# Gates as one float32 matmul per token, a longer router, and a first norm that waits per tile of x

### What does this kernel compute?

```
def peer_channel_mixer(h, w_q, sub_keys, u, v):
    q = (hf @ w_q).reshape(n_tok, PEER_HEADS, 2, PEER_HALF)
    sub = jnp.einsum('thpc,hpkc->thpk', q, sub_keys)
    top_s, top_i = lax.top_k(sub, PEER_TOPK)
    ...
    best_s, best_pos = lax.top_k(cand_s, PEER_TOPK)
    expert_idx = jnp.take_along_axis(cand_i, best_pos, axis=-1)
    gates = jax.nn.softmax(best_s, axis=-1)
    ...
        act = jnp.einsum('cd,ced->ce', xb, u[idx])
        a = (g * jax.nn.gelu(act, approximate=False)).astype(xb.dtype)
        return jnp.einsum('ce,ced->cd', a, v[idx])
```

### Which lines change?

The diff does five things. It replaces the two fp32r matmuls of a token by one float32 matmul; `oh1` and `oh2` become float32 and the gate is no longer taken apart. It makes `oh2` per token, in one VectorE operation that compares iota with the token's column of j and multiplies by its column of gates, in place of a comparison and a product per quad. It evicts a quad with the four tokens innermost, both in the source and in the destination. It sets H from 28 to 36 in layer 0 and from 20 to 40 in layer 1, and gives layer 0 a third high half. And it lets the first norm wait for each tile of x and for the gains by themselves, and puts the first chunk's split into that norm, ahead of the copies of the turned banks. Hunks that only drop the counters of what is gone are left out.

```diff
@@ -219,9 +219,9 @@
         c = self.chunks + k
-        products, per = used
         act.wait_ge(self.raw_landed[c % RAW], 16 * (c // RAW + 1))
         if k >= self.slots[0]:
+            products, per = used
             act.wait_ge(products.sem, products.base + (k + 1 - self.slots[0]) * per)
@@ -261,17 +261,17 @@
-        landed = self.counter("setup_landed")
+        gains_landed = self.counter("gains_landed")
+        self.x_landed = [self.counter(f"x_landed{tile}") for tile in CONV.tiles]
...
                 for tile in CONV.tiles:
-                    sp.dma_start(self.x(tile), a["x"][tile * P:(tile + 1) * P, :]).then_inc(landed.sem, 16)
-                sp.dma_start(self.gains[:], a["gains"].rearrange("g p k -> p g k")).then_inc(landed.sem, 16)
+                    sp.dma_start(self.x(tile), a["x"][tile * P:(tile + 1) * P, :]).then_inc(self.x_landed[tile].sem, 16)
+                sp.dma_start(self.gains[:], a["gains"].rearrange("g p k -> p g k")).then_inc(gains_landed.sem, 16)
                 self.load_first(sp, 0, first_src)
-                sp.wait_ge(landed.sem, 16 * (CONV.n + 1))
@@ -327,6 +326,8 @@ norm, ScalarE
                         for m, tile in enumerate(tiles):
+                            if first:
+                                act.wait_ge(self.x_landed[tile].sem, 16)
...
+                    if first:
+                        self.split_hi(act, None, 0)
+                        act.wait_ge(self.counter("gains_landed").sem, 16)
                     for k in range(DK):
                         act.wait_ge(turned.sem, turned.base + k + 1)
@@ -348,6 +352,9 @@ norm, VectorE
+                    if first:
+                        self.split_lo(dve, 0)
+                        dve.wait_ge(self.counter("gains_landed").sem, 16)
                     for k in range(DK):
                         dve.wait_ge(hi_done.sem, hi_done.base + k + 1)
@@ -716,13 +723,13 @@
-        H = 20 if span.by_rows else 28
+        H = 40 if span.by_rows else 36
...
-        slots = (3, 3) if span.by_rows else (2, 2)
+        slots = (3, 3) if span.by_rows else (3, 2)
@@ -757,33 +764,27 @@
-            g_parts = t("gate_parts_t", [P, 2, room], F32R)
...
-            oh1 = t("hot1", [P, OHS, QUAD, P], F32R)
-            oh2 = t("hot2", [P, OHS, QUAD, 2, P], F32R)
+            oh1 = t("hot1", [P, OHS, QUAD, P])
+            oh2 = t("hot2", [P, OHS, QUAD, P])
...
-                return of_group[:, :, at:at + QUAD].rearrange("p i t -> p t i")
+                return of_group[:, :, at:at + QUAD]
@@ -880,7 +881,7 @@
-                            act.activation(quad_gates(q), quad_bank[q % QBANKS][:].rearrange("p (t i) -> p t i", t=QUAD),
+                            act.activation(quad_gates(q), quad_bank[q % QBANKS][:].rearrange("p (t i) -> p i t", t=QUAD),
                                            ACT.Copy).then_inc(quad_out.sem, 1)
@@ -903,7 +904,6 @@
-                    act.activation(g_parts[:, 0, :], qbank[2], ACT.Copy).then_inc(rounded.sem, 1)
@@ -961,9 +961,7 @@
-                    dve.wait_ge(rounded.sem, rounded.base + 1)
-                    dve.tensor_tensor(g_parts[:, 1, :], turned[:, 2, :], g_parts[:, 0, :].bitcast(F32), ALU.subtract).then_inc(g_lo_n.sem, 1)
-                    dve.wait_ge(g_lo_n.sem, g_lo_n.base + 1)
+                    dve.wait_ge(turned_out.sem, turned_out.base + 3)
@@ -974,13 +972,13 @@
-                            dve.wait_ge(hot2.sem, hot2.base + q - 1)
-                            dve.tensor_tensor(match[q % 2], iota4, row(1, q), ALU.is_equal).then_inc(matched.sem, 1)
                         for q in quads_of(j):
-                            dve.wait_ge(matched.sem, matched.base + q + 1)
                             dve.wait_ge(quad.sem, quad.base + q + 1 - OHS)
-                            dve.tensor_tensor(oh2[:, q % OHS], match[q % 2].unsqueeze(2).to_broadcast([P, QUAD, 2, P]), gate_rows(q),
-                                              ALU.mult).then_inc(hot2.sem, 1)
+                            for r in range(QUAD):
+                                t2 = q * QUAD + r
+                                placed = dve.tensor_scalar(oh2[:, q % OHS, r, :], self.iota[:], turned[:, 1, t2:t2 + 1],
+                                                           turned[:, 2, t2:t2 + 1], ALU.is_equal, ALU.mult)
+                            placed.then_inc(hot2.sem, 1)
@@ -1034,8 +1032,7 @@
-                                pe.matmul(token, oh1[:, q % OHS, r, :], oh2[:, q % OHS, r, 0, :], start=True, stop=False)
-                                last = pe.matmul(token, oh1[:, q % OHS, r, :], oh2[:, q % OHS, r, 1, :], start=False, stop=True)
+                                last = pe.matmul(token, oh1[:, q % OHS, r, :], oh2[:, q % OHS, r, :], start=True, stop=True)
@@ -1276,7 +1273,9 @@
-            self.norm("c", 0, h_hi, h_lo, CONV)
+            self.begin(0, True, ctx, "first")
+            self.norm("c", 0, h_hi, h_lo, CONV, first=True)
+            self.end()
```

More of the change, by code:

```diff
@@ L290, in setup @@
         const.base += 4
-        landed.base += 16 * (CONV.n + 1)
     def rsqrt_steps(self, dve, root_ready, v, y, t):
@@ L303, in rsqrt_steps, with norm @@
         ch.link(dve, dve.tensor_tensor(y, y, t, ALU.mult))
-    def norm(self, tag, gain, h_hi, h_lo, span, xn=None, made=False):
+    def norm(self, tag, gain, h_hi, h_lo, span, xn=None, made=False, first=False):
         nc = self.nc
@@ L740, in expert_acts @@
         ring_sem = [c(f"ring_stored{r}") for r in range(RING)]
[L741 to L744, removed]
+        routed, exped, gated, turned_n, turned_out = (
+            c(n) for n in ("routed", "gate_exp", "gated", "pick_turned", "pick_out"))
+        located, absed, hot1_act, hot1_dve, hot2, quad, quad_out = (
+            c(n) for n in ("places_located", "abs_ready", "hot1_ready_act", "hot1_ready_dve", "hot2_ready",
                            "quad_done", "quad_out"))
@@ L765, in expert_acts @@
             gt = sub[:].rearrange("p (i t) -> p i t", t=W) if span.by_rows else sub[:].rearrange("p (r i t) -> p r i t", r=2, t=GT)
-            oh1 = t("hot1", [P, OHS, QUAD, P], F32R)
-            oh2 = t("hot2", [P, OHS, QUAD, 2, P], F32R)
+            oh1 = t("hot1", [P, OHS, QUAD, P])
+            oh2 = t("hot2", [P, OHS, QUAD, P])
             spare = spare[:].rearrange("p s c -> p (s c)").rearrange("p (n r k) -> p n r k", n=4, k=P)
-            away, match = [spare[:, n] for n in (0, 1)], [spare[:, n] for n in (2, 3)]
+            away = [spare[:, n] for n in (0, 1)]
             iota4 = self.iota[:].unsqueeze(1).to_broadcast([P, QUAD, P])
@@ L776, in row @@
                 return turned[:, n, q * QUAD:(q + 1) * QUAD].unsqueeze(2).to_broadcast([P, QUAD, P])
-            def gate_rows(q):
-                of_quad = g_parts[:, :, q * QUAD:(q + 1) * QUAD].bitcast(F32).rearrange("p a r -> p r a")
-                return of_quad.unsqueeze(3).to_broadcast([P, QUAD, 2, P])
             def quad_gates(q):
@@ L1063, in expert_acts @@
                          *((ring_sem[r], 16 * len(range(r, stores, RING))) for r in range(RING)), (rows_ready, turned_fours), (four_turned, turned_fours),
-                         (routed, 1), (exped, 1), (gated, 1), (turned_n, 3), (turned_out, 3), (rounded, 1), (g_lo_n, 1),
-                         (located, groups), (absed, pairs), (hot1_act, pairs), (hot1_dve, pairs), (matched, nq), (hot2, nq),
+                         (routed, 1), (exped, 1), (gated, 1), (turned_n, 3), (turned_out, 3),
+                         (located, groups), (absed, pairs), (hot1_act, pairs), (hot1_dve, pairs), (hot2, nq),
                          (quad, nq), (quad_out, nq),
```

### Where does the old version spend its time?

One profiled execution on the slowest core, in us unless ns is written; L12 is line 12 of the kernel. 1 busy time (PEld: TensorE's weight loads), 2 busy tenths in 40 slices (PEclk: granted clock), 3 DMA queues, 4 the chain that ended last, 5 costly groups with the idle time before them and its releaser, 6 DMA issues. The chain is left out here.

```text
span 2210.3 us, 27836 instructions; the slowest of 8 cores (2184.5 to 2210.3 us)
## 1 busy us (share of the span) xinstructions
PE 1929.4 (87%) x11108; PEld 1760.5 (80%) x11108; DVE 1443.2 (65%) x2091; ACT 1103.2 (50%) x1254; POOL 62.0 (3%) x51
## 2 busy tenths in 40 slices
PE   4977999999999994999999997787667799978886
PEld 3976999999999994999999996565555577756664
DVE  2273279898777763455555534557659999877785
ACT  3233343337777772333333323325545599856564
POOL 0000000201000000000000000000201100000000
PEclk9988988899999997999999998898999899989998
DMA  5323455565767778777777722226167789999993
GB/s 172 115 84 105 136 140 174 174 177 150 218 215 209 226 228 257 225 240 242 245 243 239 248 96 102 88 95 209 39 228 242 234 270 310 303 290 322 327 314 140
DMA packets 141568, 445.98 MB, mean 202 GB/s; under 512 B 9600, under 2 KB 97664, under 8 KB 98944
## 3 DMA queue, kind: packets, MB, share of 16 engines
q1 hardware_dynamic: 105696, 393.87, 55.9%
q10 hardware_dynamic: 35744, 50.34, 6.9%
HBM read 393.33 MB, written 50.86 MB: 201 GB/s over the span
## 5 line engine op out<-in xcount | busy, mean ns | idle before, releaser
L237 DVE TENSOR_TENSOR w_lo<-raw,w_hi 128x2048 fp32r<-128x2048 f32 x257 | 606.5, 2363 | 477.6 <-ACT w_hi L226 476.7
L226 ACT ACTIVATE w_hi<-raw 128x2048 fp32r<-128x2048 f32 x257 | 491.5, 1913 | 368.5 <-PE y L257 194.6
L255 PE MATMUL acc_pu<-h_hi_p,w_hi 128*128 128x320 f32 x1024 | 329.4, 322 | 7.0 <-DVE w_lo L237 5.7
L256 PE MATMUL acc_pu<-h_lo_p,w_hi 128*128 128x320 f32 x1024 | 326.2, 319 | 0.0
L257 PE MATMUL acc_pu<-h_hi_p,w_lo 128*128 128x320 f32 x1024 | 326.2, 319 | 0.0
L255 PE MATMUL y<-a_hi,w_hi 128*128 128x320 f32 x688 | 215.0, 312 | 29.0 <-DVE a_lo L1188 19.5
L256 PE MATMUL y<-a_lo,w_hi 128*128 128x320 f32 x688 | 214.6, 312 | 0.0
L257 PE MATMUL y<-a_hi,w_lo 128*128 128x320 f32 x688 | 214.4, 312 | 0.0
L255 PEld LDWEIGHTS acc_pu<-h_hi_p,w_hi 128*128 128x128 f32 x1024 | 203.6, 199 | 9.9 <-DVE w_lo L237 8.5
L256 PEld LDWEIGHTS acc_pu<-h_lo_p,w_hi 128*128 128x128 f32 x1024 | 203.5, 199 | 0.0
L257 PEld LDWEIGHTS acc_pu<-h_hi_p,w_lo 128*128 128x128 f32 x1024 | 203.4, 199 | 0.0
(11 more groups left out here) (348 smaller groups left out, 3933.5 us busy)
## 6 DMA issues: line engine op xcount, KB each, us to landing
raw<-in_peer_u SPq DMA_DIRECT2D x128, 1024.0 KB, 7.0
raw<-in_peer_v SPq DMA_DIRECT2D x128, 1024.0 KB, 12.4
expert_acts<-acts_ring ACTq DMA_DIRECT2D x64, 320.0 KB, 4.9
expert_gates<-sub ACTq DMA_DIRECT2D x10, 2048.0 KB, 15.2
a_raw<-expert_acts SPq DMA_DIRECT2D x15, 1280.0 KB, 8.7
a_gate<-expert_gates SPq DMA_DIRECT2D x15, 1280.0 KB, 16.0
raw<-in_peer_wq SPq DMA_DIRECT2D x16, 1024.0 KB, 8.2
raw<-in_a_w_in SPq DMA_DIRECT2D x12, 1024.0 KB, 6.8
```

Of the source, the lines that this page charges most:

```text
L226: act.activation(self.hi(k), self.raw[:, c % RAW, :], ACT.Copy).then_inc(self.hi_ready, 1)
L237: eng.tensor_tensor(self.lo(k), self.raw[:, c % RAW, :], self.hi(k).bitcast(F32), ALU.subtract).then_inc(self.lo_of[c][0], 1)
L255: pe.matmul(out, lhi, rhi, start=first, stop=False)
L256: pe.matmul(out, lhi, rlo, start=False, stop=False)
```

### What were the times without the change?

| | us |
|---|---|
| Median of 3 runs | 2218.82 (2218.23 to 2221.15) |
| The profiled execution's own time | 2212.08 |
| Its span, slowest core (core 3) | 2210.3 |
| Spans of the eight cores | 2184.5 to 2210.3 |

### Did it help?

The edit saved 1.5% of the run time.

The changed kernel takes 2187.7 us, the kernel before 2218.53 in the same set of runs: ratio 0.985, 95% interval [0.9821, 0.988], about 33 us or 1.5% faster. The prediction was 2195.0 in 2176 to 2214. The time lies inside, but it is the sum of two terms that missed on opposite sides: layer 0's activations gave far more than was written down, layer 1's less than nothing on some cores.

A forecast was written before the change was run, and what follows sets the result against it. Bounds: start waits, TensorE in layer 0's activations, VectorE and ScalarE in layer 1's. On core 3, −10.4 (start), −5.2 (layer 0) and −8.2 (layer 1) sum to −23.8, giving 2195.0 us from the median 2218.82; range 2176 to 2214.

The forecast's parts named there:

- Start: Before the first product: earlier squares and the first split moved into the norm save 10.4 us, bounds −4.3 and −11.
- Gate matmuls: Gates: one fp32 matmul per token for two fp32r ones changes nothing, 0, at most 4 us either way.
- Rows per token: Gate rows on VectorE: a pair of quads falls from 4.5 to 2.4 us, at 0.22 us an operation.
- Eviction: Quad evictions from PSUM: one follows the next after 0.54 us instead of 0.94.
- second and third rivals: Jumping PSUM read: eviction stays at 0.94 us, total −10.2 (chance 0.17); or costs 1.9 us, total +68 (0.10).
- Layer 0: Layer 0's expert activations: longer router saves 5.2 us on core 3, 14.5 on core 0; bounds −22 and +9.
- So TensorE's idle time goes: Layer 0's router over 36 chunks: VectorE's 6.0 us a chunk lies under TensorE's, leaving some 3 us idle.
- the third high half only loosens this: Layer 0's gates: TensorE's 9.8 us a chunk hides VectorE and ScalarE; the third high half was given no gain.
- First rival: Layer 0: the low clock lasts through the longer router, layer 0 +9, total −9.6, 2209.2 us; chance 0.15.
- Layer 1: Layer 1's routing and gates: 257.8 us instead of 266, −8.2; bounds −19 and +5.4.
- transfers at 3.59 pace it: 147: Layer 1's routing: transfers at 3.59 us a chunk pace 41 chunks, 147 us, plus 4 for the picks.
- Total: Whole kernel: −23.8 us on core 3, giving 2195.0 us; chance of the forecast case 0.58.

The follow-up runs named there:

- rows_old: Changed kernel with the gate rows and matmuls of the kernel before, and two high halves in layer 0; ratio 1.0003 to the kernel before.
- evict_old: Changed kernel with the old order of the eviction; layer 1's gates took 103.5 us instead of 91.2, no total ratio given.
- l1_h20: Changed kernel with layer 1's router back to 20 chunks, layer 0's kept at 36; ratio 0.9831 to the kernel before.
- l1_h24: Changed kernel with layer 1's router over 24 chunks, the rest as changed; ratio 0.981 to the kernel before.
- l0_h28: Changed kernel with layer 0's router back to 28 chunks, three high halves and layer 1's 40 chunks kept; ratio 0.9924 to the kernel before.

### Why the prediction came out as it did

**Start**, −10.4: −8.7 on core 3. The mechanism is as written; the block's end was mis-sized, as SyncE's issues took up to 6.21 us (core 6). Over the eight cores the sub-scores begin 8.2 to 10.2 us earlier.

**Gate matmuls**, 0: on core 0 64.19 us for 528 records from 580 to 790 us, 122 ns against 118, some 3 us for all 896. Inside the bound of 4.

**Rows per token**, 2.4 us a pair: 0.69 + 8 x 0.27 = 2.8. Right in kind, and 0.27 us an operation where 0.22 was taken. With 40 chunks of router the rows are worth 17 us of layer 1's gates (rows_old), the eviction 12 (evict_old); the rows also make room for the third high half.

**Eviction**, 0.54 us: 60.0 / 112 = 0.536. The second and third rivals fall with it.
By the rule of the Trainium skill, "SBUF — State Buffer", section "Door 1: The DMA port swizzle", the four fp32 side by side fill a 16-byte line of SBUF and are accessed at full bandwidth; the trace agrees (585 ns against 1128). By the other half, PSUM lines of 8 bytes, the prediction let the jumping read pay; here it doesn't (585 ns, against 597 for L597, which copies 512 elements in a row from PSUM to a row in SBUF). The page speaks of matmuls there, and it was the prediction that stretched it to ScalarE.

**Layer 0**, −5.2 on core 3 and −14.5 on core 0: −29.5 and −23.6. This is where the time came from. The step that failed is "So TensorE's idle time goes", which was put down to 36 chunks and VectorE's 6.0 us a chunk, with "the third high half only loosens this". The runs show the reverse: longer router alone 0.5 us, third half 9.1 at 28 chunks and 16.5 at 36. The size failed too, as the idle time was read off busy time: matmul records stretched by waits hid a few us more (153.08 us busy for 1022 records in core 0's stretch from 285 to 446 us, 149.8 ns each against 146.3; the clock was granted at 0.99 there, so part of that is the clock). And on core 3 the forecast kept the clock of 0.81, which this execution didn't have there: of the 29.5 us, 9.2 are what it had cost core 3 in the kernel before (556.1 against 546.9 on core 1), which is luck of the execution; then, taken in this order, 3.3 are the gates, 9.1 the third half at 28 chunks and 7.9 the chunks on top.

**First rival**, the low clock through the longer router: not seen in the changed kernel's layer 0. Where a low clock did come there with 36 chunks, in l1_h20's core 2, it lasted as in the earlier trace rows and not longer (in l1_h24's core 6 it was over by 320 us):

```profile
277.00:446.00 169.00, 169.00 (x1039) 169.00 (x1038) 133.72 (x448) 61.75 (x66) 13.78 (x3) 0.82 0.53 179
446.00:536.00 90.00, 90.00 (x616) 90.00 (x615) 81.64 (x254) 36.34 (x39) 9.26 (x2) 1.00 0.61 195
```

Its routing took 299.7 instead of 282.7 us, 17 us, where it had cost the kernel before 9 (252.3 against 243.0). I take it that the pauses of the kernel before took up the rest; l0_h28's cores 4 and 5, with three high halves and 28 chunks, stand between (246.7 against 234.0, 13 us).

**Layer 1**, −8.2: −0.6 on core 3, +9.4 on core 0. Two steps failed. One is "transfers at 3.59 pace it: 147": the transfers paused (DMA at 0.92, 4.1 us a chunk) and a chunk took 3.7 to 3.9 even where they didn't, so that the routing was 9 us longer than forecast at its shortest (176.5 against 112.3 + 55) and up to 17 on the cores of this execution. The other is that the packed gates have no term for the clock: 91 us at 0.99 to 1.00, 102 to 104 at 0.81 to 0.84. But a step was missing as well. The prediction's own terms, with 20 chunks kept and the new eviction, give 96 + 16 x (2.69 x 2.33 + 1.84 + 1.08) x 1.064 = 252 us, less than the 257.8 that it summed for 40. It priced the parts together, and so didn't see that one of them took back what another gave.

**Total**: 2187.7 for 2195.0. On core 3, 24 us more than forecast came from layer 0 and 2 us less from the start, and 8 us less from layer 1; on core 0, 9 more from layer 0 and 18 less from layer 1. That the total came so near is luck: these offset each other, and the chance of 0.58 was given to a case whose terms were off by that much.

### What carries over to other kernels?

Price every part of a change against the same change without it: here one line (40 chunks in layer 1) took back 8 us or more of what the other parts had gained, and that stood in the numbers already. Where an engine pauses while none of its suppliers is full, count buffers on each hand-over before spreading work: one more buffer gave 9 to 17 us, the spreading nothing without it. Take a transfer pace over to another stage only after asking whether the engine that frees the buffers has other work there (4.4 us a chunk beside the router, 3.7 to 3.9 behind it), and compute idle time from the count of instructions by their undisturbed pitch, not from busy time.

### What was not expected of the hardware?

ScalarE reads PSUM 512 bytes apart at no cost that shows (585 ns for 512 elements), while writes 4 bytes at a time, far apart, double the time (1128 to 1141 ns, against 597 for a copy in a row). A stage that TensorE, VectorE and ScalarE each fill (87.16, 85.05 and 87.45 of 88 us) lengthens with a lower granted clock of TensorE, which stood at 0.99 to 1.00 on some cores and at 0.81 to 0.84 on others in the same execution: 91 against 102 to 104 us. A granted clock of 0.81 in layer 0's router ended at 440 to 448 us on some cores, with 28 and with 36 chunks of router, and by 320 on another; where it lasted to 440 us it cost 9 us in the kernel with TensorE's pauses and 17 in the one without.
